# One TensorE loop over the expert periods, and the embedding behind the fifth expert step

### Which function is being tuned?

```python
def moe(x, w_r, b_r, w1, b1, w2, b2):
    ...
    for e in range(N_EXPERTS):
        hdn = xt @ w1[e] + b1[e]
        gate = jnp.minimum(hdn[:, :D_FF_EXPERT], SWIGLU_LIMIT)
        up = jnp.clip(hdn[:, D_FF_EXPERT:], -SWIGLU_LIMIT, SWIGLU_LIMIT)
        act = (up + 1.0) * gate * jax.nn.sigmoid(SWIGLU_ALPHA * gate)
        out = out + combine[:, e:e + 1] * (act @ w2[e] + b2[e])
    return out.reshape(B, T, D)
    ...
    # in the trunk:
        h = h + moe(rmsnorm(h, g_ffn[l]), w_r[l], b_r[l], w1[l], b1[l], w2[l], b2[l])
        gate = jax.nn.sigmoid(rmsnorm(h, g_ple[l]) @ w_pg[l] + b_pg[l])
        h = h + gate * (p[l] @ w_pp[l])
    return rmsnorm(h, g_final), ...
```

### What was edited?

`EMBED_BLOCK`, the number of periods ahead of the embedding, goes from 3 to 1, and the loops over the periods ahead of it, on TensorE and on ScalarE, are left out. TensorE then runs five unrolled steps, the embedding, one loop over all the other whole periods, and the two last steps. The steps themselves, the loads and their order of issue are as they were.

```diff
-    EMBED_BLOCK = 3
+    EMBED_BLOCK = 1
...
             n = before_last + 1
-            with act.Fori(PERIOD, EMBED_BLOCK * PERIOD) as i:
-                step(i)
             take_embed()
-            with act.Fori(EMBED_BLOCK * PERIOD, before_last) as i:
+            with act.Fori(PERIOD, before_last) as i:
                 step(i)
             step(before_last, True)
...
             n = blocks * PERIOD + LAST
-            with pe.Fori(1, EMBED_BLOCK) as period:
-                for r in range(PERIOD):
-                    step(period, r)
             pe.wait_ge(wpickT_ready, EMBED_BLOCK * PERIOD + 1)
             pe.wait_ge(h_added, EMBED_BLOCK * PERIOD + NT + 1)
             pe.wait_ge(wpp_in, 16)
```

### What does the profiler show before the change?

How to read it: one execution, slowest core, us unless ns; L and a number is a source line. 1 busy time by engine, 2 the same in 40 slices (tenths; PEclk the granted TensorE clock), 3 DMA queues, 4 the chain that set the end, 5 groups by cost and what they waited for, 6 DMA issues and landing times.

```text
span 1073.2 us, 14429 instructions
## 1 busy us (share of the span) xinstructions
PE 1047.9 (98%) x5874; PEld 493.4 (46%) x5874; DVE 271.8 (25%) x755; ACT 166.0 (15%) x298; POOL 17.4 (2%) x26
## 2 busy tenths in 40 slices
PE   9999999999999999999999999999999999999997
PEld 7873544444444444444444444434444333334466
DVE  6673611111111111111111111111111111111143
ACT  3631411111111110011111011111111011001134
POOL 1100200000000000000000000000000000000001
PEclk9999999999999999999999999999999999999999
DMA  9976899999999999999999999999999999999931
GB/s 328 379 289 245 316 423 431 428 431 429 429 431 431 426 428 431 431 433 432 431 429 429 429 429 427 431 429 430 431 432 434 431 431 431 431 423 428 423 142 41
DMA packets 28667, 426.97 MB, mean 398 GB/s; under 512 B 4480, under 2 KB 5504, under 8 KB 10200
## 3 DMA queue, kind: packets, MB, share of 16 engines
q1 hardware_dynamic: 28632, 426.45, 94.2%
HBM read 424.61 MB, written 1.43 MB: 397 GB/s over the span
## 4 chain that ended last, share of the span: by engine, by line
PE 81%; DMA 18%; DVE 1%; ACT 0%; issue 0%; SPq 0%; ACTq 0%
PE bank L1592 31%; PE bank L1628 18%; DMA ring<-in_w 17%; PE bank L1499 5%; PE bank L1259 4%; PE bank L1480 3%; PE bank L1703 3%; PE bank L1340 3%; PE bank L1526 2%; PE bank L1608 2%; PE bank L1491 2%; PE bank L1272 1%; PE bank L1615 1%; PE bank L1570 1%; PE bank L1426 1%; PE bank L1483 1%
## 5 line engine op out<-in xcount | busy, mean ns | idle before, releaser
L1592 PE MATMUL bank<-ring,xgT 128*64 128x512 f32 x2040 | 445.7, 593 | 13.5 <-DMA ring<-in_w 13.3
L1592 PEld LDWEIGHTS bank<-ring,xgT 128*64 128x64 f32 x2040 | 146.1, 137 | 294.3 <-issue 266.0
L1628 PE MATMUL bank<-ring,actT 128*64 128x512 f32 x1024 | 233.6, 599 | 0.4 <-ACT actT L692 0.4
L1140 DVE TENSOR_SCALAR wpick<-slot_no,pos,share 128x128 f32<-128x128 f32 (+1 forms) x96 | 27.1, 339 | 378.6 <-PE bank L1592 378.6
L1628 PEld LDWEIGHTS bank<-ring,actT 128*64 128x64 f32 x1024 | 68.0, 136 | 115.0 <-issue 110.6
L690 ACT ACTIVATE sig<-gmin 128x512 f32<-128x512 f32 x32 | 20.1, 630 | 438.6 <-DVE gmin L1146 438.6
L1078 DVE TENSOR_TENSOR xgT<-bank,vecT 128x512 f32<-128x512 f32 x32 | 22.1, 691 | 208.8 <-PE bank L1491 208.0
L1499 PE MATMUL bank<-wpickT,y 64*128 64x256 f32 x528 | 66.2, 390 | 0.5 <-ACT y L706 0.5
L1499 PEld LDWEIGHTS bank<-wpickT,y 64*128 64x128 f32 x528 | 48.3, 187 | 31.6 <-issue 26.0
L703 ACT ACTIVATE y<-bank 128x512 f32<-128x512 f32 x31 | 18.5, 597 | 227.3 <-PE bank L1628 227.3
L1146 DVE TENSOR_SCALAR gmin<-bank 128x512 f32<-128x512 f32 x32 | 22.1, 692 | 106.3 <-PE bank L1592 106.3
(11 more groups left out here) (289 smaller groups left out, 614.3 us busy)
## 6 DMA issues: line engine op xcount, KB each, us to landing
ring<-in_w SPq DMA_DIRECT2D x53, 4096.0 KB, 33.9
ring<-in_w SPq DMA_DIRECT2D x85, 2048.0 KB, 31.1
w_in<-in_w_in SPq DMA_DIRECT2D x3, 2048.0 KB, 13.3
w_out<-in_w_out SPq DMA_DIRECT2D x1, 4096.0 KB, 23.9
w_pg<-in_w_pg SPq DMA_DIRECT2D x4, 1024.0 KB, 23.6
w_in<-in_w_in SPq DMA_DIRECT2D x3, 512.0 KB, 6.9
h<-in_x_prompt SPq DMA_DIRECT2D x1, 1024.0 KB, 8.7
w_pp<-in_w_pp SPq DMA_DIRECT2D x1, 1024.0 KB, 9.1
```

Source lines behind the costliest of these rows:

```text
L1140: ins = dve.tensor_scalar(wpick[0:rows, t, :], slot_no[0:rows, :], pos[0:rows, t, bass.ds(i, 1)], share[0:rows, t, bass.ds(i, 1)], ALU.is_ ...
L1592: ins = pe.matmul(bank[part][r, :], xgT[:, (k % FOUR) * W1_QUADS + k // FOUR, :], w[:, c:c + HALF], start=False, stop=(k == W1_SLOTS - 1), ...
L1628: ins = pe.matmul(bank[2][CAP * m:CAP * (m + 1), :], actT[:, half:half + CAP], pair[:, c:c + HALF], start=(f == 0), stop=(f == FF // P - 1 ...
```

### What were the times without the change?

| | |
|---|---|
| median of 3 runs | 1074.76 us (1074.31 to 1076.33) |
| profiled execution, its span | 1073.2 us |
| TensorE (PE) busy | 1047.9 us, 98% |
| VectorE, ScalarE busy | 271.8 us, 166.0 us |
| DMA queue of the loads and stores (q1) | 426.45 MB, 94.2% of 16 engines' span |
| instruction queue (q8) | 28 packets, 0.46 MB, 0.2% |
| chain that ended last | PE 81%, DMA 18%, DVE 1% |
| TensorE's waits for the ring | 13.3 us, 10 times, longest 1.4 us |

### What happened to the run time?

The kernel now needs 0.84% more time.

The changed kernel takes 1084.58 us (1083.75 to 1085.3), against 1074.76 us before: a ratio of 1.0084, 95% interval 1.0073 to 1.0095. It is slower by 0.84%, some 9 us (9.8 us between the two medians).

The account below looks back on a forecast made before the run. The weight stream, not TensorE, was taken to set the pace from about 686 us, the end being its last byte plus the tail. Terms of −0.25 us and 0 to 1 us meant no change: 1074.8 us, range 1073.2 to 1077.2.

Parts of the forecast that it names:

- One of the copies of five steps goes, which saves some 0.1 MB of code and 0.25 us: TensorE's instruction queue: of 0.46 MB moved, an estimated 0.1 MB goes, about 0.25 us less at 428 GB/s.
- TensorE's time in the middle counts only if it makes the weight queue run dry: Mid-kernel: shorter TensorE steps only move it nearer the weight stream, whose last byte plus the tail sets the end.
- The stream survives the embedding behind the fifth step, at a cost of 0 to 1 us: Near 262 us: a gap of about 15.8 us against 19.2 us to landing; thin queue adds 0 to 1 us.
- The way to slower that was named, an idle stream at 262 us and 1078 us: Queue only some 13 us deep near 262 us: stream idle about 3 us, end near 1078 us; slower 0.14.

### Why the prediction failed

The forecast was no change, 1074.8 us in a range of 1073.2 to 1077.2; measured were 1084.58 us.

**The main cause** of the 9 us is code loading at the loop's back edge, the jump from its last instruction to its first. Moving the embedding ahead of the one loop shifted the loop by 64 instructions in TensorE's program, to a place at which its code wasn't kept, and after each of the four back edges the loop's code was loaded again: 58 packets of code in place of 28, four pauses of 2.8 to 3.8 us, each with a spell at half the granted clock behind it, in all 24.5 us. With nothing changed but the place of the loop's first instruction (slot 176 of a block of 256 instructions, one packet of code) the pauses vanished and the kernel took 1076.18 us, 1.0007 of the kernel before; 32 slots further on (slot 208) they were all back, 59 packets and 1085.13 us.

**One of the copies of five steps goes, which saves some 0.1 MB of code and 0.25 us: this step failed.** It put the code at −0.25 us and the loop's back edges at nothing, where they took 24.5 us. The program did shrink, from 0.46 to 0.36 MB, but what was moved doubled to 0.95 MB. The forecast took code traffic for a matter of length, and loops for free. Free they were in the kernel before only because its loops stayed loaded. Its trace had shown that: no packet of code from 400 to 540 us and none from 680 to 980 us, while TensorE ran the same loop of about 1,601 instructions again. That row would have said that a back edge's price hangs on the code being kept, and that moving the loop puts this at stake.

**TensorE's time in the middle counts only if it makes the weight queue run dry: wrong in size.** The stream does rule, but only as long as TensorE's own chain is shorter. With the loop at slot 176, twelve steps late in the run take 1020.80 − 674.22 = 346.6 us, where TensorE alone needs 12 x 27.57 = 330.8 us: the slack is 15.7 us. The back edges took 24.5 us. The difference is 8.8 us, against 8.4 us between 1084.58 and 1076.18 us. That they agree so closely is partly luck: with the loop at slot 208 the four back edges took 21.1 us, 5.4 over the slack, and the kernel was 9.0 us slower than at slot 176. There the stream dipped further (290 GB/s from 300 to 310 us, against 323) and TensorE met it again, on a ring transfer from 930.76 us on. So the sum holds for the changed kernel, and the stream takes a share that isn't in it. In the changed kernel the ring's waits, 13.3 us before, are down to none: the slack is used up and TensorE sets the end.

**The stream survives the embedding behind the fifth step, at a cost of 0 to 1 us: about right.** Behind the embedding the transfers took 14 us to land in place of 19, and the stream didn't stop. It dipped to 334 GB/s for 10 us a step later, some 2 us of stream; what of it reached the end in the changed kernel isn't shown. One loop at slot 176, with the early embedding and without refetches, came out at 1.0007 (0.9997 to 1.0016) of the kernel before, some 0.8 us; that is no difference that the interval can tell from none. With the embedding early and the two loops kept, so that one back edge refetched, it was 3 us (1.0031, 1.0021 to 1.0041).

**The way to slower that was named, an idle stream at 262 us and 1078 us**, isn't what happened: the changed kernel never waits for the ring.

**How the place decides.** A loop of about 1,601 instructions that begins at slot 176 of a block ends at 176 + 1,601 = 1,777, within seven blocks of 256; from slot 208 it ends at 1,809, in an eighth. By this count seven were kept and eight were not. The runs bracket the limit between these two slots; that it lies at the edge of the block is inferred. The Trainium skill ("Runtime: NRT & Kernel Launch", "Instruction fetch mechanics") says that instructions are refilled in 16 KiB blocks of 256 and that TensorE's memory for them holds 128 KiB, which is eight blocks. The packets agree on the block (0.95 MB in 58 is 0.0164 MB each), and a refetching pass takes nine packets: the eight touched and one more. That seven stay and eight don't would follow if a block behind the loop is always fetched ahead and takes the eighth place. That is argued from the packet count, not shown. The same section also says that a taken branch fetches its target if that isn't within a two-page window; here TensorE went back over seven blocks without a packet, so for this engine the measurement decides otherwise.

The slot isn't the loop's position in the compiled program, which starts elsewhere in a block when it is loaded. Taken within a block of 256, the two loops before begin at 103 and 237 and the changed one at 167: 167 + 1,601 = 1,768 would be seven blocks, and it was fetched again; 237 + 1,601 = 1,838 would be eight, and it was kept. The traces place two of the loops. From the loop's first product to the second packet of code behind it, TensorE ran 328 recorded products and weight loads with the loop at slot 176 and 292 at slot 208; it ran 288 in the changed kernel and 344 in the first loop before. By these counts the changed loop lies near slot 212 and the first loop before near 160. That is an estimate from four counts, and it fits the rule.

**What stays open:** why the stream's dip comes at about 300 us and not at the embedding; and the 2 us between the kernel with early embedding and two loops and the one with the loop at slot 176, of which nine more packets of code against the kernel before, and six fewer, explain some 0.25 MB, 0.6 us at 430 GB/s; and what the half clock adds to a back edge, as one that ran at full clock throughout (two loops, early embedding) cost 6.8 us, in two pauses of 2.99 us.

### What carries over to other kernels?

Before moving code ahead of a large hardware loop, look at the instruction queue in the passes after the first: if it is silent there, the loop is kept, and anything that shifts or lengthens it can make every back edge load it again. Count the loop's instructions, add the slot at which it begins when loaded (its position in the compiled program misleads), and see how many blocks of 256 it touches; where that is near seven, fix its place, which is one argument of the loop here, and worth 8 us. Slack to the stream is a budget to be worked out in us (the pitch of the bound stretch less the engine's own pitch), not a reason to leave an engine's pauses out of the sum.

### What did the runs show that was not expected?

- A back edge that refetched cost TensorE 4.8 to 6.9 us over nine of them (four in the changed kernel, four with the loop at slot 208, one with two loops), more than its first pause of 2.8 to 3.9 us. Behind seven of them the granted clock fell to 0.50 (1.2 GHz), as from 415.5 to 418.7 us in the changed kernel, 10 products in 3.2 us.
- A move of 32 instructions, from slot 176 to slot 208, was worth 9 us, nearly 1%.
- A loop of 1,601 instructions on TensorE ran five passes with its code loaded once: 22 packets for a program of some 5,600 instructions.
